# A two-layer hybrid decoder step: gate rows beside the output projection, no row division, weight remainders on VectorE, split mixing steps

## The chip, the core and the metric

The kernel runs on one core of one Trainium2 chip. The metric is the device time of one execution in microseconds (us), the median of several runs. Profiles are of one execution.

## The reference, cut to what matters

1024 prompt tokens and 8 sample tokens go through two layers. Each layer projects the normalised input to four head groups, mixes each in its own way, and follows with an output projection, a squared-ReLU feed-forward and a gated addition (PLE):

```
for l in range(2):
    u = rmsnorm(h) @ w_in                 # 1024 -> 3080, split among the groups
    y_a = rglru(conv4(a_x), gates wr, wi) * gelu(a_g)
    y_b = sliding-window attention(b_q, b_k, b_v), window 128, sinks, rotary
    y_c = hgrn2(c_q, c_f, c_i) chunked, decays per channel; rmsnorm * silu(c_g)
    y_d = mlstm(d_q, d_k, d_v, i, f): logf = log_sigmoid(f); rmsnorm * sigmoid(d_o)
    h += concat(y_a, y_b, y_c, y_d) @ w_out
    h += square(relu(rmsnorm(h) @ w_up)) @ w_down
    h += sigmoid(h @ w_ple_gate) * (p[l] @ w_ple_proj)
```

All is float32, and the eight recurrent states of both token groups are outputs too.

## The kernel before, in words

**Quarters.** Activations lie transposed, channels on the 128 partitions. A layer is worked in two halves of the tokens, which makes four quarters q: q = 0 and 2 have 512 tokens (one tile), q = 1 and 3 have 512 + 8 tokens (two tiles of 260). A quarter is the input projection with the mixing (`mixer`), `wout` (8 units), the feed-forward (`feed`: 32 `up` units, 64 half units `down`) and 8 `ple` units. The planner `blend` mixes the mixing steps of quarter q + 1 into the feed-forward of quarter q by the numbers of `WEIGHT` (a mixing step becomes due after its share of the dense time). The first quarter has no feed-forward before it, so its mixing steps are filled with `ahead` units: the input projection of quarter 1, whose results go to DRAM (`out_e`) and come back by `load` steps later. How many of them follow a step stands in `AFTER`.

**A dense unit.** A float32 product is three fp32r products: hi*hi, lo*hi and hi*lo (lines 644 to 646). One unit multiplies one weight tile of 128x1024 with 8 blocks: 24 matrix products per token tile into one of three PSUM banks `pj`. ScalarE rounds the weights to `w_hi` (`split_hi`, line 1072), GpSimd subtracts to get the remainder `w_lo` (`split_lo`, line 1559), each up to the third weight from the unit's own (`JOBS[x][-1] + 3`). VectorE reads the bank after the unit ("evicts" it) and so frees it.

**Queues.** `ORDER` is one list of steps, `_sequence` turns it into `STEPS`, and every engine walks the same list and issues its own part of each step in this order, so each engine's queue is fixed. A mixing step has a part `pre` (inputs made by VectorE, ScalarE, GpSimd), `pe` (its products) and `post` (what reads them). In `_sequence` the parts `pe` and `post` are held back until after the next dense unit, or until the next mixing step comes. A `down` is half a unit, and it ends the hold as well.

**Steps around the change.** `rows` 0 to 6 (VectorE line 1770 to 1810, ScalarE 1139 to 1150) work out the mLSTM's gate rows on 4 partitions: log-sigmoid, running sums and maxima. `rowsT` brings them across with small products (lines 738 to 754). `conv` is the four-tap convolution (1821 to 1837). `gate` multiplies with the recurrent gate blocks (`mix`, line 728, three PSUM banks of its own; ScalarE's sigmoid, line 1174, frees them), two blocks and so four products of 260 columns per step in quarters 1 and 3. `hE`, `hQ`, `hP` are the HGRN2 chunk: in each of 16 chunks (4 per quarter) seven levels of decays are subtracted, exponentiated and multiplied with q on VectorE and with k on GpSimd. For levels 0 to 5 `diagonal` writes q's part into a block-diagonal tile `q_diag`, two operations of 64 partitions per level, and `hP` multiplies at full height (line 912); level 6 uses two products of 64 rows (line 916). `copied` writes the level products into `att` under a mask (line 2091). `hdiag` takes products of q and k from GpSimd (1577, PE line 871).

In quarter 1 the rows stand in `mixer(1)`, after the output projection of quarter 0; the steps `conv` of quarter 1 already stand beside the units `wout` of quarter 0.

Of the kernel before, what the change touches and what calls it, by code (L numbers as in the profile page):

```python
# [57 lines left out]
for _n, _s in _sizes.items():  # L58
# [10 lines left out]
WEIGHT = dict(rows=0.7, conv=1.0, gate=0.7, lru=1.0, rope=0.7, ropeE=0.7, rot=1.0, vt=0.6, attn=1.6, hprep=1.0, hE=1.2, hQ=0.8,  # L69
              hP=1.3, mc=1.0, mden=1.0, gnorm=0.8, load=0.0, xin=0.3)  # L70
# [6 lines left out]
def mixer(q):  # L77

    b = q % 2
# [7 lines left out]
    o += ([] if ahead else [('conv', q, j, n) for j in range(2) for n in range(2)]) + [('rows', q, 2), ('gate', q, 0)]  # L87
    o += (take(q, 'ag0') if q > 1 else []) + [('rows', q, 3), ('gate', q, 1), ('rows', q, 4)]
    o += (take(q, 'ag1') if q > 1 else []) + [('rows', q, 5), ('lru', q, 0), ('rows', q, 6), ('lru', q, 1), ('rowsT', q)]
# [8 lines left out]
    o += [('vt', q, 1), ('vt', q, 2)] + ([] if ahead else take(q, 'cf0', 'cf1')) + [('hprep', q, 0), ('hprep', q, 1)]  # L98
    o += ([] if ahead else take(q, 'cq0', 'cq1')) + [('hprep', q, 2), ('hdiag', q), ('hprep', q, 3)]
# [6 lines left out]
    if ahead:  # L106
        o += take(q, 'cg0', 'cg1', 'dv0', 'dv1', 'dq0', 'dq1') + [('gnorm', q, 0), ('gfin', q, 0)] + take(q, 'dk0', 'dk1')
        o += [('gfin', q, 1)] + take(q, 'do0', 'do1') + [('vt', q, 3), ('vt', q, 4)]
    else:
        o += take(q, 'cg0') + [('gnorm', q, 0)] + take(q, 'cg1', 'dv0') + [('gfin', q, 0)] + take(q, 'dv1')  # L110
# [7 lines left out]
    return o + [('gnorm', q, 1), ('gfin', q, 2), ('gfin', q, 3)]  # L118
# [20 lines left out]
def blend(mix, ff, spare):  # L139
# [4 lines left out]
    for x in mix:  # L144
# [5 lines left out]
        else:  # L150
# [8 lines left out]
AFTER = {('rows', 1): 2, ('conv', 0, 1): 2, ('conv', 1, 1): 2, ('gate', 0): 1, ('gate', 1): 1, ('rows', 5): 2, ('lru', 1): 2,  # L159
# [4 lines left out]
         ('mc', 0, 0): 1, ('mc', 0, 1): 1, ('mden', 0): 1, ('mden', 1): 1, ('mden', 2): 1, ('gnorm', 1): 1}  # L164


def _order():
# [11 lines left out]
    for q in range(4):  # L179
        ahead = [('load', 1, 'ax0'), ('load', 1, 'ax1')] + [('conv', 1, j, n) for j in range(2) for n in range(2)]  # L180
        for n in range(KT):
            o += [('wout', q, n)] + ([ahead[n]] if q == 0 and n < 6 else [])
# [11 lines left out]
def _sequence():  # L194

    out, held = [], []
    for x in ORDER:
        if x[0] in AUX:
# [3 lines left out]
        elif x[0] in DENSE:  # L202
            out, held = out + [(x, 'dense')] + held, []
        else:
            out, held = out + held + [(x, 'pre')], []
# [10 lines left out]
def _tables():  # L216
# [3 lines left out]
    for x, part in STEPS:  # L220
# [23 lines left out]
        if part == 'pe':  # L244
            if what in ('gate', 'gnorm'):
                names = [x + (i,) for i in range(2)]
            elif what in ('rope', 'rot', 'norm1', 'norm2'):
                names = [x]
            else:
                names = []  # L250
            for name in names:
                mixes[name] = m
                m += n
# [53 lines left out]
def build(nc, x_in, consts, rope_in, par_in, w_in, p_in, kc_in, vc_in, hs_in, cs_in,  # L307
          y_out, e_out, so_out, kv_out, kc_out, vc_out, hp_out, cp_out, hs_out, cs_out):
    with ExitStack() as ctx:
# [96 lines left out]
        rows8, row_z, row_t1, row_t2, row_ln, row_f, row_b = (slot(a) for a in (8, 6, 7, 2, 3, 4, 5))  # L406
        early = flat(6, 2)[:, 0:8 * CH].rearrange("p (n t) -> p n t", n=8)
        q_diag = flat(15, 2)[:, 0:8 * CH].rearrange("p (l j h t) -> p l j h t", l=4, j=2, h=2)
# [142 lines left out]
        def _(sp):  # L551
# [22 lines left out]
            def load(x):  # L574
# [5 lines left out]
                if name == 'ax0':  # L580
                    sp.wait_ge(nm_v, 4)
                elif name == 'gates':
                    sp.wait_ge(mm, SHOT[('wout', 0, KT - 1)] + 1)
                elif name == 'q0':
                    sp.wait_ge(rows_a, 3 * q + 3)
# [17 lines left out]
                if name == 'gates':  # L603
                    sp.dma_start(rows8[0:4, :], dma[0:4]).then_inc(g_ld, 16)
                    sp.dma_start(row_z[0:4, :], dma[32:36]).then_inc(e_ld[n % LOAD_SEMS], 16)
# [24 lines left out]
        def _(pe):  # L630
# [99 lines left out]
            def rows(x):  # L730
                q = x[1]
                pe.wait_ge(rows_a, 3 * q + 3)
# [25 lines left out]
            def gate(x):  # L758
                q, g = x[1:]
                for j in range(2):  # L760
                    pe.wait_ge(conv_v, 2 * q + j + 1)
                    mix(MIX[('gate', q, g, j)], q, pc(q // 2, 'wr' if g == 0 else 'wi', j * P, P), slot(11 + j))
# [11 lines left out]
            def vtrans(x):  # L774
# [10 lines left out]
                if v not in (0,):  # L785
                    pe.wait_ge(vt_c, 5 * q + v)
                for c in range(NC):
                    last = pe.transpose(pm[:, 4, c * P:(c + 1) * P], slot(SLOT[VT[v]])[:, c * CH:(c + 1) * CH], ident)
# [96 lines left out]
            def hP(x):  # L885
                q, c, s = x[1:]
                g = NC * q + c
                if s == 0:
# [11 lines left out]
                    pe.wait_ge(hc_kq, 3 * g + 2)  # L900
                if s == 1:
                    pe.wait_ge(hc_kk, 3 * g + 3)
                    pe.wait_ge(hc_kq, 3 * g + 3)
                    pe.wait_ge(hc_lv, 8 * g + 5)
                if s < 2:
                    for l in (range(4), range(4, 7))[s]:
                        bank, at = LEV_AT[l]
                        el, half = level(l), 1 << l
# [642 lines left out]
        def _(pool):  # L1551
# [11 lines left out]
            def dense(x):  # L1563
                split_lo(JOBS[x][-1] + 3)
# [951 lines left out]
```

## Time and profile before

| | us |
|---|---|
| median of 3 runs (2971.11 to 2977.39) | 2973.47 |
| the profiled execution's own time | 2969.13 |
| its span in the trace | 2966.9 |
| TensorE busy with products | 2818.4 |
| GpSimd busy, of it on `w_lo` | 1440.4, 1051.3 |
| VectorE busy | 1347.5 |
| ScalarE busy | 1114.2 |

Busy time is of the one profiled execution. The granted TensorE clock averages 0.975 of full speed over the span. Engine names in rows: PE is TensorE, DVE is VectorE, ACT is ScalarE, POOL is GpSimd.

### The profile page before, as it was taken

How to read it: one execution, taken by the hardware profiler on the slowest of the kernel's cores; microseconds unless marked ns; L12 is line 12 of the kernel's file. 1: busy time of each engine (PE TensorE's matmuls, PEld its weight loads, DVE VectorE, ACT ScalarE, POOL GpSimd, SP SyncE). 2: the span in 40 equal slices, each digit the busy share in tenths (PEclk: the TensorE clock that was granted, in tenths of full speed). 3: DMA queues.
4: the chain of work that ended last, by engine and by line, in shares of the span. 5: the costliest groups of instructions: out<-in, count | busy, mean ns of one | idle time of the engine just before them, and what ended most of it. 6: DMA issues, size and time to landing. Idle time of an engine off the chain costs nothing.

```text
span 2966.9 us, 43775 instructions
## 1 busy us (share of the span) xinstructions
PE 2818.4 (95%) x17944; PEld 2495.7 (84%) x17944; DVE 1347.5 (45%) x2398; ACT 1114.2 (38%) x1728; POOL 1440.4 (49%) x896
## 2 busy tenths in 40 slices
PE   7998998899989999999999899999999999999998
PEld 6878776677867898989998887878789779999998
DVE  6647346556645545435442266544453423222222
ACT  5442334542333444433332344533333243322222
POOL 3336333445734744446642554434664265555453
PEclk9999999999999999999998999999999899999999
DMA  4322222332232432222222242323222234233232
GB/s 163 111 86 65 86 73 78 109 104 82 79 102 80 136 106 79 85 78 85 81 80 63 72 150 79 107 66 100 85 85 81 65 91 153 93 93 93 92 94 86
DMA packets 85717, 274.20 MB, mean 92 GB/s; under 512 B 9994, under 2 KB 10762, under 8 KB 85520
## 3 DMA queue, kind: packets, MB, share of 16 engines
q1 hardware_dynamic: 71312, 243.23, 26.3%
q10 hardware_dynamic: 14208, 28.18, 2.7%
q8 instruction: 143, 2.34, 0.3%
q14 instruction: 54, 0.44, 0.0%
HBM read 251.31 MB, written 20.06 MB: 91 GB/s over the span
## 4 chain that ended last, share of the span: by engine, by line
PE 78%; DVE 6%; POOL 4%; ACT 3%; issue 2%; DMA 1%; ACTq 0%; SPq 0%; DVEq 0%; POOLq 0%
PE pj L644 23%; PE pj L646 23%; PE pj L645 23%; POOL w_lo L1559 2%; DVE sl L1656 2%; PE pm L728 1%; PE pm L912 1%; POOL m_lo L1629 1%; ACT w_hi L1072 1%; PE pm L993 1%; DMA out_y<-res 1%; PE pm L1012 1%; PE pm L820 1%; DVE wide L2091 0%; PE pm L832 0%
## 5 line engine op out<-in xcount | busy, mean ns | idle before, releaser
L1559 POOL TENSOR_TENSOR w_lo<-w_raw,w_hi 128x1024 fp32r<-128x1024 f32 x428 | 1051.3, 2460 | 1038.5 <-ACT w_hi L1072 1038.0
L644 PE MATMUL pj<-m_hi,w_hi 128*128 128x260 f32 (+1 forms) x2320 | 748.0, 322 | 18.1 <-POOL w_lo L1559 7.5
L646 PE MATMUL pj<-m_hi,w_lo 128*128 128x260 f32 (+1 forms) x2320 | 732.6, 316 | 0.0
L645 PE MATMUL pj<-m_lo,w_hi 128*128 128x260 f32 (+1 forms) x2320 | 732.3, 316 | 0.0
L644 PE MATMUL pj<-hid,w_hi 128*128 128x260 f32 (+1 forms) x1920 | 631.0, 329 | 21.0 <-POOL hid L1622 9.9
L646 PE MATMUL pj<-hid,w_lo 128*128 128x260 f32 (+1 forms) x1920 | 622.3, 324 | 0.0
L1072 ACT ACTIVATE w_hi<-w_raw 128x1024 fp32r<-128x1024 f32 x428 | 447.7, 1051 | 394.9 <-PE pj L646 373.7
L645 PE MATMUL pj<-hid,w_hi 128*128 128x260 f32 (+1 forms) x1536 | 496.6, 323 | 0.0
L644 PEld LDWEIGHTS pj<-m_hi,w_hi 128*128 128x128 f32 x2320 | 442.4, 191 | 55.5 <-POOL w_lo L1559 12.9
L645 PEld LDWEIGHTS pj<-m_lo,w_hi 128*128 128x128 f32 x2320 | 441.7, 190 | 31.5 <-issue 3.4
L646 PEld LDWEIGHTS pj<-m_hi,w_lo 128*128 128x128 f32 x2320 | 441.7, 190 | 28.8
L1656 DVE TENSOR_TENSOR res<-res,pj 128x260 f32<-128x260 f32 (+1 forms) x432 | 219.2, 511 | 465.7 <-PE pj L646 463.7
L644 PEld LDWEIGHTS pj<-hid,w_hi 128*128 128x128 f32 x1920 | 368.0, 192 | 56.0 <-POOL hid L1622 10.7
L646 PEld LDWEIGHTS pj<-hid,w_lo 128*128 128x128 f32 x1920 | 367.1, 191 | 28.9
L1622 POOL TENSOR_TENSOR hid<-hsq,hid 128x520 fp32r<-128x520 f32 (+1 forms) x128 | 170.7, 1333 | 334.2 <-ACT hsq L1465 334.1
L645 PEld LDWEIGHTS pj<-hid,w_hi 128*128 128x128 f32 x1536 | 294.7, 192 | 22.7 <-issue 1.7
L644 PE MATMUL pj<-n_hi,w_hi 128*128 128x512 f32 (+1 forms) x800 | 279.4, 349 | 15.5 <-DVE n_lo L1698 9.7
L2274 DVE SCALAR_TENSOR_TENSOR relu<-pj,nrm 128x260 f32<-128x260 f32 (+1 forms) x192 | 98.4, 515 | 397.9 <-PE pj L646 380.1
L646 PE MATMUL pj<-n_hi,w_lo 128*128 128x512 f32 (+1 forms) x800 | 273.1, 341 | 0.0
L645 PE MATMUL pj<-n_lo,w_hi 128*128 128x512 f32 (+1 forms) x800 | 273.0, 341 | 0.0
L1464 ACT ACTIVATE hid<-relu 128x520 fp32r<-128x520 f32 (+1 forms) x128 | 80.9, 632 | 350.0 <-DVE relu L2274 184.9
L1656 DVE TENSOR_TENSOR sl<-sl 64x128 f32<-64x128 f32 (+6 forms) x370 | 201.1, 555 | 22.9 <-ACT wide L1348 10.5
(318 smaller groups left out, 3254.4 us busy)
## 6 DMA issues: line engine op xcount, KB each, us to landing
w_raw<-in_w SPq DMA_DIRECT2D x428, 512.0 KB, 3.5
out_e<-stage SPq DMA_DIRECT2D x23, 260.0 KB, 3.8
sl<-out_e SPq DMA_DIRECT2D x23, 260.0 KB, 4.0
out_y<-res ACTq DMA_DIRECT2D x16, 260.0 KB, 4.6
out_y<-res ACTq DMA_DIRECT2D x16, 256.0 KB, 4.6
x_b<-in_x SPq DMA_DIRECT2D x4, 520.0 KB, 13.7
res<-in_x ACTq DMA_DIRECT2D x8, 260.0 KB, 4.7
res<-out_y ACTq DMA_DIRECT2D x8, 260.0 KB, 5.4
```

The costliest lines, as they stand in the source:

```text
L644: pe.matmul(out, wh, hi[:, k, c0:c1], start=(k == 0), stop=False)
L645: pe.matmul(out, wh, lo[:, k, c0:c1], start=False, stop=False)
L646: last = pe.matmul(out, wl, hi[:, k, c0:c1], start=False, stop=(k == n - 1))
L728: pe.matmul(pm[:, (m + t) % 3, 0:c1 - c0], lhs, rhs[:, c0:c1], start=True, stop=True).then_inc(mixm, 1)
L820: last = pe.matmul(pm[64 * hh:64 * hh + 64, 4, j * CH:(j + 1) * CH], vb[:, c + h, 64 * hh:64 * hh + 64], pt[:, 2 * hh + j, h, :], start=(h ...
L912: last = pe.matmul(out, el[:, j, :], q_diag[:, l % 4, j], start=True, stop=True)
L1072: act.activation(w_hi[:, j % HI_BUFS, :], w_raw[:, j % RAW_BUFS, :], ACT.Copy).then_inc(hi_made, 1)
L1464: act.activation(hid_hi[:, r, 0:tok], relu[:, r % 2, 0:tok], ACT.Square)
L1559: pool.tensor_tensor(w_lo[:, j % RAW_BUFS, :], w_raw[:, j % RAW_BUFS, :], w_hi[:, j % HI_BUFS, :].bitcast(F32), ALU.subtract).then_inc(lo_ ...
L1622: pool.tensor_tensor(hid_lo[:, r, 0:tok], hsq[:, r % 2, 0:tok], hid_hi[:, r, 0:tok].bitcast(F32), ALU.subtract).then_inc(ff_l, 1)
L1656: return dve.tensor_tensor(o, a, b, op)
L2274: dve.scalar_tensor_tensor(relu[:, r % 2, c0:c1], pj[:, s % BANKS, 0:c1 - c0], 0.0, nrm2[:, c0:c1], ALU.max, ALU.mult).then_inc(ev[s % BAN ...
```

## The change

- **Remainders on VectorE.** `split_lo` goes from GpSimd's queue to VectorE's. There it follows VectorE's part of each dense step, so behind that unit's eviction.
- **Rows of quarter 1.** They move from `mixer(1)` to the units `wout` of quarter 0, beside `conv`, with tiles of their own. `rowsT` stands behind the last `wout` unit.
- **Rows, all quarters.** The reciprocal goes: four operations without it take the place of the four that divided.
- **Chunk.** `q_diag` and `diagonal` go. q's part is multiplied in place, one operation per level, and all levels use two products of 64 rows.
- **Split steps.** `gate` and `gnorm` become one step per block; `vt` alternates between two PSUM banks; the rotary table is loaded later; ScalarE's square of q0 waits for one of two LRU halves.
- **Holding.** Products of a mixing step wait for two whole units (a `down` counts half), or for the next mixing step.
- **Order.** In quarter 0 two `ahead` units move from `conv` to `hdiag`; the units `cq0` and `cq1` stand earlier; weights of the planner change.

```diff
-WEIGHT = dict(rows=0.7, conv=1.0, gate=0.7, ... gnorm=0.8, ...)
+WEIGHT = dict(rows=0.7, conv=1.0, gate=0.5, ... gnorm=0.6, ...)
...
-        o = take(q, 'gates', 'ag0', 'ag1') + [('rows', q, 0), ('rows', q, 1)]
+        o = take(q, 'ag0', 'ag1')
...
+        o += [('gate', q, g, j) for g in range(2) for j in range(2)] + [('lru', q, 0), ('lru', q, 1)]
...
-AFTER = {('rows', 1): 2, ('conv', 0, 1): 2, ('conv', 1, 1): 2, ...
+AFTER = {('rows', 1): 2, ('hdiag',): 2, ('conv', 1, 1): 2, ...
+BESIDE = [[('load', 1, 'gates'), ('load', 1, 'ax0'), ('load', 1, 'ax1')], [('rows', 1, 0), ('conv', 1, 0, 0)],
+          [('rows', 1, 1), ('conv', 1, 0, 1)], [('rows', 1, 2), ('conv', 1, 1, 0)], [('rows', 1, 3), ('conv', 1, 1, 1)],
+          [('rows', 1, 4)], [('rows', 1, 5)], [('rows', 1, 6), ('rowsT', 1)]]
...
+        if late and x[0] not in ('sq', 'resid'):
+            out, held, late = out + held, [], False
...
         elif x[0] in DENSE:
-            out, held = out + [(x, 'dense')] + held, []
+            out.append((x, 'dense'))
+            passed += 0.5 if x[0] == 'down' else 1.0
+            late = passed >= 2.0
...
-                    pe.wait_ge(hc_kq, 3 * g + 2)
+                    pe.wait_ge(hc_kq, 2 * g + 2)
...
-                            if l < 6:
-                                out = pm[:, bank + j, :].rearrange("p (h s) -> p h s", h=2)[:, :, at:at + 64]
-                                last = pe.matmul(out, el[:, j, :], q_diag[:, l % 4, j], start=True, stop=True)
-                                continue
                             for hh in range(2):
                                 r = slice(64 * hh, 64 * hh + 64)
-                                last = pe.matmul(pm[:, bank + hh, j * 256 + at:j * 256 + at + 64], el[r, j, :],
-                                                 el[r, j, half:], start=True, stop=True)
+                                last = pe.matmul(pm[:, bank + hh, j * 256 + at:j * 256 + at + 64], el[r, j, :], odd[r, j],
+                                                 start=True, stop=True)
...
-            def dense(x):
-                split_lo(JOBS[x][-1] + 3)
...
+                    link(dve.scalar_tensor_tensor(f, t2, -1.0, t1, ALU.add, ALU.subtract))
                 elif i == 2:
-                    link(dve.tensor_scalar(t2, t2, -1.0, 1e-30, ALU.add, ALU.max))
-                    link(dve.reciprocal(t2, t2))
+                    link(dve.tensor_scalar(t2, t2, -0.5, 1.5, ALU.mult, ALU.add))
+                    link(tt(f, f, t2, ALU.mult))
+                    link(tt(ln, ln, f, ALU.subtract))
                 elif i == 3:
-                    link(tt(t2, t2, t1, ALU.mult))
-                    link(tt(ln, ln, t2, ALU.mult))
...
-                    for lev in ((0, 1), (2, 3))[g - 1]:
-                        last = diagonal(lev, qs)
+                    for lev in GROUPS[g - 1]:
+                        e1 = halves(level(lev), lev)[1]
+                        last = tt(e1, e1, halves(qs, lev)[1], ALU.mult)
...
-                    diagonal(4, qs)
-                    diagonal(5, qs).then_inc(hc_kq, 1)
...
+            split_lo(1)
             for x, part in STEPS:
+                if x == ('job', 0, 'gates'):
+                    split_lo(3)
                 if x[0] in steps[part]:
                     steps[part][x[0]](x)
+                if part == 'dense':
+                    split_lo(JOBS[x][-1] + 3)
```

## Rows read from the trace of the kernel before

**Rows 1.** The page, busy time of each engine.
```profile
PE 2818.4 (95%) x17944; PEld 2495.7 (84%) x17944; DVE 1347.5 (45%) x2398; ACT 1114.2 (38%) x1728; POOL 1440.4 (49%) x896
```

**Rows 2.** Windows: stretch, length, busy PE, PEld, DVE, ACT, POOL, clock, DMA share, GB/s.
```profile
118.00:310.00 192.00, 169.99 (x1175) 152.52 (x1176) 110.62 (x229) 64.53 (x120) 84.84 (x87) 0.95 0.26 79
424.00:472.00 48.00, 45.61 (x184) 34.92 (x183) 32.03 (x40) 13.18 (x18) 24.35 (x12) 0.96 0.27 88
472.00:548.00 76.00, 59.54 (x259) 46.99 (x260) 43.19 (x64) 42.64 (x63) 29.38 (x14) 0.91 0.31 98
548.00:975.00 427.00, 398.00 (x1972) 317.62 (x1971) 236.88 (x404) 164.39 (x282) 211.26 (x156) 0.98 0.28 89
```

**Rows 3.** Waits of PE: us in total, times, longest.
```profile
PE pm L728 <- ACT sl L1174: 19.4, 5, 10.4
PE pj L644 <- POOL w_lo L1559: 18.3, 14, 3.8
PE pm L912 <- DVE wide L2091: 13.8, 6, 3.5
```

**Rows 4.** Groups of instructions by line: busy us, mean ns, idle before.
```profile
L1559 POOL TENSOR_TENSOR w_lo<-w_raw,w_hi 128x1024 fp32r<-128x1024 f32 x428 | 1051.3, 2460 | 1038.5 <-ACT w_hi L1072 1038.0
```

**Rows 5.** Timeline, DVE: start us, us; 1024 columns, then two three-input operations.
```profile
584.97 1.23 DVE L1656 TENSOR_TENSOR sl<-sl,tiny 128x1024 f32<-128x1024 f32 x1
...
447.14 2.77 DVE L1825 SCALAR_TENSOR_TENSOR sl<-sl,par 128x509 f32<-128x509 f32 x1
...
450.47 0.75 DVE L1825 SCALAR_TENSOR_TENSOR sl<-sl,par 128x510 f32<-128x510 f32 x1
```

**Rows 6.** Timeline, DVE, two output projection units of quarter 0.
```profile
438.23 0.69 DVE L1656 TENSOR_TENSOR res<-res,pj 128x512 f32<-128x512 f32 x1 [2.35 <-PE pj L646]
439.71 0.75 DVE L2250 SCALAR_TENSOR_TENSOR m_lo<-res,par,m_hi 128x512 fp32r<-128x512 f32 x1 [0.79 <-ACT m_hi L1451]
443.81 0.69 DVE L1656 TENSOR_TENSOR res<-res,pj 128x512 f32<-128x512 f32 x1 [2.75 <-PE pj L646]
```

**Rows 7.** Timeline, DVE and ACT: parts of the rows of quarter 1.
```profile
490.30 3.39 DVE L1782 RECIPROCAL sl<-sl 4x520 f32<-4x520 f32 x1
493.72 0.69 DVE L2274 SCALAR_TENSOR_TENSOR relu<-pj,nrm 128x512 f32<-128x512 f32 x1
494.33 1.40 DVE L1656 TENSOR_TENSOR sl<-sl 4x520 f32<-4x520 f32 x2
506.81 1.26 DVE L1792 TENSOR_TENSOR_SCAN sl<-sl,carry 4x512 f32<-4x512 f32 x1
...
521.09 0.63 ACT L1146 ACTIVATE sl<-sl 4x512 f32<-4x512 f32 x1
```

**Rows 8.** Timeline, PE: the waits of gate, rope and hdiag.
```profile
497.44 1.23 PE L728 MATMUL pm<-sl,par 128*128 128x260 f32 x2 [10.45 <-ACT sl L1174]
...
541.33 1.14 PE L728 MATMUL pm<-sl,cst 128*128 128x260 f32 x4 [3.17 <-ACT sl L1212]
...
220.00 3.54 PE L871 MATMUL pm<-cst,wide 128*128 128x2 f32 x16 [2.97 <-POOL wide L1577]
```

**Rows 9.** DVE's groups in 240 to 306 us, the chunks of quarter 0.
```profile
L1656 DVE TENSOR_TENSOR sl<-sl 64x128 f32<-64x128 f32 x32 | 11.0, 344 | 0.4
L1656 DVE TENSOR_TENSOR sl<-sl 128x128 f32<-128x128 f32 x21 | 8.9, 447 | 0.5 <-ACT wide L1348 0.3
L1656 DVE TENSOR_TENSOR sl<-lev,sl 64x128 f32<-64x128 f32 x8 | 7.3, 908 | 2.1 <-PE pm L912 2.0
```

**Rows 10.** Timeline, PE: level products of one chunk, old form and level 6.
```profile
240.57 1.95 PE L912 MATMUL pm<-sl 128*128 128x128 f32 x16
...
248.76 0.66 PE L916 MATMUL pm<-sl 64*128 64x64 f32 x8
```

**Rows 11.** Timeline: first units of quarter 2.
```profile
1090.00 0.80 PE L644 MATMUL pj<-n_hi,w_hi 128*128 128x512 f32 x1
...
1093.87 0.68 DVE L1735 TENSOR_TENSOR sl<-pj,nrm 4x512 f32<-4x512 f32 x1
```

More of the change, by code:

```diff
@@ L68 @@
 NO_PE = ('rows', 'conv', 'lru', 'ropeE', 'hprep', 'hE', 'hQ', 'soft', 'supd', 'sout', 'gfin', 'mprep', 'send')
-WEIGHT = dict(rows=0.7, conv=1.0, gate=0.7, lru=1.0, rope=0.7, ropeE=0.7, rot=1.0, vt=0.6, attn=1.6, hprep=1.0, hE=1.2, hQ=0.8,
-              hP=1.3, mc=1.0, mden=1.0, gnorm=0.8, load=0.0, xin=0.3)
+WEIGHT = dict(rows=0.7, conv=1.0, gate=0.5, lru=1.0, rope=0.7, ropeE=0.7, rot=1.0, vt=0.6, attn=1.6, hprep=1.0, hE=1.2, hQ=0.8,
+              hP=1.3, mc=1.0, mden=1.0, gnorm=0.6, load=0.0, xin=0.3)
 def take(q, *names):
@@ L77, in mixer, with gnorm @@
 def mixer(q):
+    def gnorm(g):
+        return [('gnorm', q, g, j) for j in range(2)]
     b = q % 2
@@ L86, in mixer @@
         o += [('rows', q, 0)] + take(q, 'ax1', *(() if b or q else ('ag0', 'ag1'))) + [('rows', q, 1)]
-    o += ([] if ahead else [('conv', q, j, n) for j in range(2) for n in range(2)]) + [('rows', q, 2), ('gate', q, 0)]
-    o += (take(q, 'ag0') if q > 1 else []) + [('rows', q, 3), ('gate', q, 1), ('rows', q, 4)]
-    o += (take(q, 'ag1') if q > 1 else []) + [('rows', q, 5), ('lru', q, 0), ('rows', q, 6), ('lru', q, 1), ('rowsT', q)]
+    if ahead:
+        o += [('gate', q, g, j) for g in range(2) for j in range(2)] + [('lru', q, 0), ('lru', q, 1)]
+    else:
+        o += [('conv', q, j, n) for j in range(2) for n in range(2)] + [('rows', q, 2), ('gate', q, 0, 0), ('gate', q, 0, 1)]
+        o += (take(q, 'ag0') if q else []) + [('rows', q, 3), ('gate', q, 1, 0), ('gate', q, 1, 1), ('rows', q, 4)]
+        o += (take(q, 'ag1') if q else []) + [('rows', q, 5), ('lru', q, 0), ('rows', q, 6), ('lru', q, 1), ('rowsT', q)]
     o += take(q, 'q0', 'q1', 'k', 'bv') + [('lru', q, 2), ('lru', q, 3), ('lru', q, 4)] if ahead else \
@@ L179, in _order @@
     for q in range(4):
-        ahead = [('load', 1, 'ax0'), ('load', 1, 'ax1')] + [('conv', 1, j, n) for j in range(2) for n in range(2)]
         for n in range(KT):
-            o += [('wout', q, n)] + ([ahead[n]] if q == 0 and n < 6 else [])
+            o += [('wout', q, n)] + (BESIDE[n] if q == 0 else [])
         o += blend(mixer(q + 1), feed(q), 3) if q < 3 else feed(q)
@@ L244, in _tables @@
         if part == 'pe':
[L245 to L252, printed above, removed]
+            if what in ('gate', 'gnorm', 'rope', 'rot', 'norm1', 'norm2'):
+                mixes[x] = m
                 m += n
@@ L758, in gate @@
             def gate(x):
[L759 to L762, printed above, removed]
+                q, g, j = x[1:]
+                pe.wait_ge(conv_v, 2 * q + j + 1)
+                mix(MIX[x], q, pc(q // 2, 'wr' if g == 0 else 'wi', j * P, P), slot(11 + j))
             def rope(x):
@@ L1176, in gate @@
             def gate(x):
[L1177 to L1180 removed]
+                q, g, j = x[1:]
+                take_mix(MIX[x], q, slot(13 + 2 * g + j), ACT.Sigmoid, bias=pc(q // 2, 'br' if g == 0 else 'bi', j))
             def lru(x):
@@ L1641, in _ @@
             steps = {
-                'dense': dict(job=dense, ahead=dense, wout=dense, up=dense, down=dense, ple=dense),
+                'dense': {},
                 'aux': dict(sq=squares, resid=residual, pload=pload, ys=ysplit),
                 'pre': dict(hdiag=hdiag, hE=hE), 'pe': {}, 'post': {}}
-            split_lo(2)
             for x, part in STEPS:
@@ L2000, in hprep @@
                     last.then_inc(hp_v, 1)
-            def diagonal(lev, qs):
-                for hh in range(2):
-                    r = slice(64 * hh, 64 * hh + 64)
-                    last = tt(q_diag[r, lev % 4, :, hh, :].rearrange("p j (n b) -> p j n b", b=1 << lev),
-                              halves(level(lev)[r], lev)[1], halves(qs[r], lev)[1], ALU.mult)
-                return last
             def hE(x):
```

124 lines of the change are left out of this document (63 added, 61 removed).

## The prediction

> **What bounds the kernel now.** I read the page first: TensorE is busy 2818 of 2967 us, the other engines under half [rows 1]. So nearly all of the time is product work that the change leaves alone, and only about 149 us of TensorE idleness and the time at the lower clock can move. The granted clock averages 0.975; a stretch at half speed (1.2 of 2.4 GHz) of length x costs x/2, so the average says that 0.025 x 2967 = 74 us are lost to it. Together 223 us.
>
> Then the windows, to see where this lies. Length less PE busy is 22.0 us in 118 to 310 (attention and chunks of quarter 0), 2.4 in 424 to 472 (its output projection), 16.5 in 472 to 548 (rows, gates, LRU of quarter 1), 29.0 in 548 to 975 (the rest of quarter 1) [rows 2]. One less the clock, times the length, gives 9.6, 1.9, 6.8 and 8.5 us beside them [rows 2].
>
> Then the waits of TensorE, to see on whom: the gate products for the sigmoid 19.4 us, dense products for `w_lo` 18.3, level products for the masked copies 13.8 [rows 3]. In each case the wait is for a queue of one engine that had something else in front, which is what I looked for in the timelines.
>
> **Remainders on VectorE.** 428 operations of 2.46 us leave GpSimd [rows 4]. On VectorE a two-input operation of 1024 columns takes 1.23 us [rows 5], so it gains 428 x 1.23 = 526 us of work. It also loses some: operations with two inputs in SBUF stand still while GpSimd works; 509 columns took 2.77 us and 510 columns, 3 us later, 0.75 [rows 5]. A typical hit is 2.0 us. For the whole I take 190 us from comparing every such operation with the short ones of its form where GpSimd's `w_lo` ran beside it, an estimate; bounds 100 and 260. VectorE ends near 1347 + 526 - 190 = 1680 us, 57%: no bound on average. What counts is its queue. `w_lo` of the unit after next now stands behind the unit's eviction. In a 512-column stage a unit lasts 5.58 us [rows 6], eviction 0.69, `w_lo` 1.23, so TensorE waits as soon as VectorE is more than 5.58 - 0.69 - 1.23 = 3.7 us late. Where this happens I go through one by one below. Elsewhere the 18.3 us of waits for GpSimd mostly go; half of them come back as waits for VectorE: -9, between -18 and +20.
>
> The Trainium skill, "GPSIMD Engine Reference", section "Key points", says that GpSimd shares its SBUF interfaces with VectorE, in contention with VectorE operations that have two SBUF inputs. This speaks against the change as much as for it, since the new `w_lo` is itself such an operation and will hold GpSimd's squares and k products. By the rule alone nothing would be saved on VectorE beyond moving the lock; by the 2.0 us hits above the lock is much longer when GpSimd holds it. The trace agrees that the lock exists, and no run here shows the reverse case.
>
> **Start of quarter 2, a new wait.** Gates, one `ax` unit and the norm's product are followed by an `ax` unit that starts at 1090.0 without a wait. VectorE's gates step waits for the norm and ends at 1093.87 + 0.68 = 1094.5 [rows 11]. Behind it now stands `w_lo` for just that unit: ready at 1095.8, a wait of 5.8 us, and some 3 us of clock after it: +9, between +6 and +12. Quarter 0 has the same order, but `split_lo(3)` is put ahead there: 0.
>
> **Output projection of quarter 0.** One unit's VectorE block lasts from 438.23 to 443.81 - 2.75 = 441.06, 2.8 us, of which 0.79 is a wait for ScalarE that can't be filled [rows 6]; with `w_lo` 4.0 of 5.58. Eight units leave 8 x 1.6 = 12.8 us free. Beside it go `conv`, some 9.5 us without the hits, and the rows: a dozen operations near 0.70, a scan of 1.26 [rows 7], four short scans and small ones, 11.5 us without the reciprocal. That is 21 us into 12.8, and unevenly: adding block by block, the block of unit 3 ends 24.4 us after the end of unit 0 where 22.4 is wanted, unit 4's at 33.4, unit 5's at 41.0, and TensorE waits 2 + 3.5 + 2 us for `w_lo`. After unit 7 `rowsT` comes at once and needs the exponentials of `rows` 6, which ScalarE does behind its own part of unit 7: eviction, two operations (1.3), a table load (1.3) and three at 0.63 [rows 7]: TensorE waits 9 us more. Together +17, between +8 (if the backlog is smaller by the contention gone) and +22.
>
> **Rows, gates and LRU of quarter 1.** The longest single wait: four gate products into three banks; the third sigmoid doesn't come for 10.45 us [rows 8]. Why: the eviction at 493.72 stood behind the reciprocal of 3.39 us and its inputs [rows 7], and ScalarE behind that. All of this goes: the rows are done, and a step has two products. The rope wait of 3.17 [rows 8] goes with the earlier LRU. With two small waits of 1.6 and 0.6 it makes -16; the split steps stand close together at the start of the feed-forward, +3; the 1.3 us wait in the first `up` is covered, -1. With the +17: +3 for the stage 424 to 548, between -10 and +12. Clock: as much comes as goes, 0.
>
> **The gates of quarter 3** have the same wait of 5.6 us (19.4 [rows 3] less 10.45 [rows 8] and three small ones). Reciprocal gone, products split: -5, clock -2.
>
> **Chunks.** In 240 to 306 us VectorE is busy nearly without a break, so the chunk period there (19.3 us) is its own. Of `diagonal` 12 operations per chunk go, at 0.34 to 0.91 [rows 9], 5.6 us; six come, at 0.45 or less [rows 9], 2.4; three half units bring 1.5 `w_lo`, 1.8; GpSimd's hits, about 1.2, go. -2.6 a chunk, 3.5 chunks: -9 of idleness, and in the later quarters, where dense units cover most, -6. `hdiag` in quarter 0: TensorE waits 2.97 us and then runs at half speed [rows 8]; two `ahead` units now stand there: -3 and -4 of clock. Level products: four levels took 1.95 us in 16 records, 0.49 a level, and level 6 in the new form 0.66 [rows 10]. 96 levels x 0.17 = +16 at most; but several in a row share their start and end, so I take +5, between 0 and +16.
>
> By the Trainium skill, "TensorEngine Tiling (Array Packing)", section "Theoretical Speedup", a dimension of 64 packs twice, up to 2x. The level products would halve, 96 x 0.24 = -23. The row of level 6 doesn't show that against the full-height ones, so the sum goes by the rows.
>
> **The rest of quarter 1** has 29 us of idleness in short waits of 2 to 3 us [rows 2]. Rows and `rowsT` no longer take their share of dense time, so each mixing step has about 4% more cover; GpSimd is free for its chunk parts; `vt` needs no emptied bank; `gnorm` is split. The new hold changes little: where one unit or two halves lie between two mixing steps the products come at the next step either way. I take -10 (without the -6 of chunks counted above), clock -4; between 0 and -20. Quarters 2 and 3 likewise: -5. Ends of the feed-forward and PLE, where TensorE waits for GpSimd's squares behind a `w_lo`: -4.
>
> **Sum.** -9 + 9 + 3 - 7 - 15 - 7 + 5 - 14 - 5 - 4 = -44. Of the terms of idleness I have counted several that are also in the waits for `w_lo` (quarter 1 and PLE), about 8, and VectorE at 57% will bring some waits that I can't place, +6: -30. The profiled execution took 2969.1, so 2939; the median of the runs lies 4.3 above it, so 2943 is what I forecast.
>
> **Rivals.**
> *VectorE's queue becomes the bound (slower).* The point is the 3.7 us lateness; in 260-column quarters the margin is 5.7 - 0.4 - 1.2 = 4.1. Place: the output projection and every chunk. For it: VectorE is busy 32.0 of 48 in 424 to 472 [rows 2] without rows and `w_lo`. Against: 45% on average [rows 1]. Price: +22 in the projection, +9 in quarter 2, +2 in each of 16 chunks, and half of the gains kept (-30): 2973 + 33 = 3006 at its worst, typically 2990.
> *Losses and gains cancel.* The projection takes +22 and the short waits of quarters 1 to 3 stay: -30 + 5 + 23 = -2, so 2971.
> *The backlog is absorbed.* If the contention gone leaves the projection at +8 and the short waits go whole: -30 - 9 - 19: 2915.
> *The hold.* That it does next to nothing is part of my forecast and changes no number.
>
> **How the numbers follow.** Forecast 0.55 (2943, own range 2925 to 2964), backlog absorbed 0.17 (2915), cancel 0.10 (2971), VectorE bound 0.18 (2990). The range 2908 to 2988 leaves about 0.1 below and 0.1 above. What a measurement can tell from no change is 0.2%, 6 us. Faster: 0.55 + 0.17 less a little that lies near 2967, 0.71; same 0.10; slower 0.19.
>
> **What would show it.** Right: the wait of gate products for the sigmoid under 5 us; a new wait of 5 to 7 us for `w_lo` on VectorE in the first units of quarter 2; a wait of 6 to 12 us before `rowsT` behind the last `wout` of quarter 0; chunk period of quarter 0 near 17 us; operations of two SBUF inputs at 0.75 where they took 2.77. Wrong: TensorE waiting for VectorE's `w_lo` by over 40 us in total, or PE busy higher by over 15 us through the level products.

## The result and the profile after

The changed kernel takes 2990.76 us (median of 4 runs, 2988.73 to 2993.94) against 2972.62 for the kernel before on the same chip: a ratio of 1.0058, 95% interval 1.0044 to 1.0073. It is slower, by 18 us. The forecast was 2943 in a range up to 2988.

The page after, busy time of each engine, as in [rows 1]:
```profile
span 2989.3 us, 44476 instructions
...
PE 2835.1 (95%) x18328; PEld 2505.4 (84%) x18328; DVE 1576.2 (53%) x2726; ACT 1126.9 (38%) x1736; POOL 420.9 (14%) x468
```
PE busy is up by 16.7 us, but not through more work: the granted clock, averaged over the span, fell from 0.975 to 0.969. At 1.2 GHz the products of 512 columns follow each other at 0.43 us instead of 0.23. Adding the stretches at that clock gives 149 us before and 186 after (27 stretches and 32), which is a loss of 18 us. TensorE's pauses of over 0.5 us sum to 137 us before and 145 after. The change didn't add work to TensorE; it moved pauses, and the clock was low more often.

Windows after, with the columns of [rows 2], over the same steps (each bound shifted to where the step now starts):
```profile
114.00:300.00 186.00, 172.75 (x1321) 156.50 (x1320) 111.95 (x227) 63.05 (x117) 36.78 (x66) 0.95 0.26 83
419.00:484.00 65.00, 48.28 (x214) 36.81 (x214) 44.72 (x83) 23.19 (x32) 5.44 (x4) 0.92 0.27 86
484.00:540.00 56.00, 45.63 (x170) 35.40 (x171) 22.30 (x32) 32.21 (x48) 5.99 (x4) 0.87 0.25 78
540.00:986.00 446.00, 417.45 (x2129) 332.68 (x2128) 257.60 (x442) 168.24 (x285) 81.44 (x101) 0.96 0.29 90
```
Length less PE busy: 13.3 us in attention and chunks of quarter 0 (22.0 before), 16.7 beside the output projection (2.4), 10.4 in gates and LRU of quarter 1 (16.5), 28.6 in the rest of quarter 1 (29.0) at a clock of 0.96 instead of 0.98. The last window is 19 us longer than before: there the prediction had 14 us of gain and more cover.

In quarter 0 the wait before `hdiag` [rows 8] is gone and the clock behind it stays up, the same window before and after:
```profile
222.00:232.00 10.00, 10.00 (x57) 10.00 (x57) 5.00 (x14) 3.34 (x5) 5.87 (x9) 0.63 0.01 2
```
```profile
222.00:232.00 10.00, 10.00 (x86) 10.00 (x86) 7.15 (x17) 3.05 (x4) 4.26 (x8) 1.00 0.39 131
```

Waits of PE, as in [rows 3]: us in total, times, longest.
```profile
PE pj L656 <- DVE w_lo L1658: 29.0, 15, 5.3
PE pm L740 <- ACT sl L1390: 11.5, 5, 3.7
PE pm L740 <- issue: 9.9, 3, 5.5
PE pm L751 <- ACT sl L1159: 8.7, 1, 8.7
PE pm L885 <- POOL wide L1574: 8.6, 2, 4.4
...
PE pm L740 <- ACT sl L1183: 6.0, 2, 4.9
```
The 19.4 us for the sigmoid have shrunk to 6.0. New are 11.5 us for L1390, ScalarE's squares of the group norms, with the 9.9 of "issue", which are three waits at the first half of a group norm (2.0, 5.5 and 2.4 us; "issue" stands where the profile shows no releaser); the kernel before waited 3.0 us there, with 1.8 of "issue" in all. Line 740 (728 before) is the helper `mix`, which multiplies for gates, group norms and rotations alike, and L1183 (L1174 before) is the helper by which ScalarE reads the products of gates and group norms. Taken by step, from the traces, the pauses of over 0.5 us at the gates sum to 15.9 us before and 8.7 after, those at the group norms to 8.1 and 21.4. The new waits foreseen are all here. PE and DVE, timeline, beside the output projection, before `rowsT`, and at the gates of quarter 2 [rows 11]:
```profile
443.16 0.50 PE L656 MATMUL pj<-hid,w_hi 128*128 128x512 f32 x1 [0.95 <-DVE w_lo L1658]
...
449.75 0.50 PE L656 MATMUL pj<-hid,w_hi 128*128 128x512 f32 x1 [0.75 <-DVE w_lo L1658]
...
458.71 0.50 PE L656 MATMUL pj<-hid,w_hi 128*128 128x512 f32 x1 [3.13 <-DVE w_lo L1658]
...
466.24 0.50 PE L656 MATMUL pj<-hid,w_hi 128*128 128x512 f32 x1 [1.69 <-DVE w_lo L1658]
...
480.79 0.27 PE L751 MATMUL pm<-cst,sl 4*128 4x4 f32 x1 [8.72 <-ACT sl L1159]
...
1103.40 0.68 DVE L1741 TENSOR_TENSOR sl<-pj,nrm 4x512 f32<-4x512 f32 x1 [10.81 <-ACT nrm L1117]
...
1106.08 0.79 PE L656 MATMUL pj<-n_hi,w_hi 128*128 128x512 f32 x1 [5.29 <-DVE w_lo L1658]
```
The contention left as predicted. Groups, `n_lo` and the sums of 512 columns in the kernel before:
```profile
L1656 DVE TENSOR_TENSOR sl<-sl 128x512 f32<-128x512 f32 x36 | 45.4, 1266 | 0.8
...
L1698 DVE SCALAR_TENSOR_TENSOR n_lo<-res,par,n_hi 128x512 fp32r<-128x512 f32 x16 | 24.9, 1558 | 7.9 <-ACT n_hi L1118 6.3 <-ACT n_hi L1496 1.6
```
and after, answering to [rows 4, 5], with `w_lo` on VectorE ahead of them:
```profile
L1658 DVE TENSOR_TENSOR w_lo<-w_raw,w_hi 128x1024 fp32r<-128x1024 f32 x428 | 540.4, 1264 | 48.4 <-ACT w_hi L1080 48.3
...
L1705 DVE SCALAR_TENSOR_TENSOR n_lo<-res,par,n_hi 128x512 fp32r<-128x512 f32 x16 | 12.0, 748 | 3.1 <-ACT n_hi L1507 2.0 <-ACT n_hi L1126 1.1
...
L1663 DVE TENSOR_TENSOR sl<-sl 128x512 f32<-128x512 f32 x36 | 26.5, 740 | 0.8
```

### The profile page after: what moved, and what is told of

The parts are those of the page before. It is cut to its first block, busy times and chain, and to the rows that moved or that the text cites. A ratio compares the mean times of both kernels' runs of the same rounds, so it can differ in the third digit from the quotient of the medians.

```text
span 2989.3 us, 44476 instructions
## 1 busy us (share of the span) xinstructions
PE 2835.1 (95%) x18328; PEld 2505.4 (84%) x18328; DVE 1576.2 (53%) x2726; ACT 1126.9 (38%) x1736; POOL 420.9 (14%) x468
## 4 chain that ended last, share of the span: by engine, by line
PE 70%; DVE 5%; ACT 2%; DMA 2%; issue 2%; POOL 1%; ACTq 0%; SPq 0%; POOLq 0%; DVEq 0%
PE pj L656 21%; PE pj L658 21%; PE pj L657 21%; DMA sl<-in_rope 1%; PE pm L925 1%; DVE w_lo L1658 1%; PE pm L740 1%; DVE sl L1663 1%; ACT sl L1278 1%; DMA out_y<-res 0%; PE pm L1001 0%; DVE relu L2272 0%; DVE tiny L1928 0%; PE pm L1020 0%; DVE sl L1926 0%
## 5 line engine op out<-in xcount | busy, mean ns | idle before, releaser
L656 PE MATMUL pj<-hid,w_hi 128*128 128x260 f32 (+1 forms) x1920 | 633.1, 330 | 21.2 <-DVE w_lo L1658 10.6
L1658 DVE TENSOR_TENSOR w_lo<-w_raw,w_hi 128x1024 fp32r<-128x1024 f32 x428 | 540.4, 1264 | 48.4 <-ACT w_hi L1080 48.3
L656 PEld LDWEIGHTS pj<-hid,w_hi 128*128 128x128 f32 x1920 | 367.9, 192 | 58.8 <-DVE w_lo L1658 14.1
L1619 POOL TENSOR_TENSOR hid<-hsq,hid 128x520 fp32r<-128x520 f32 (+1 forms) x128 | 172.0, 1344 | 1737.4 <-ACT hsq L1476 1737.4
L656 PE MATMUL pj<-n_hi,w_hi 128*128 128x512 f32 (+1 forms) x800 | 282.7, 353 | 19.4 <-DVE w_lo L1658 10.3
L656 PEld LDWEIGHTS pj<-n_hi,w_hi 128*128 128x128 f32 x800 | 153.9, 192 | 42.4 <-DVE w_lo L1658 12.4
```

The source lines that it names most:

```text
L656: pe.matmul(out, wh, hi[:, k, c0:c1], start=(k == 0), stop=False)
L1619: pool.tensor_tensor(hid_lo[:, r, 0:tok], hsq[:, r % 2, 0:tok], hid_hi[:, r, 0:tok].bitcast(F32), ALU.subtract).then_inc(ff_l, 1)
L1658: dve.tensor_tensor(w_lo[:, j % RAW_BUFS, :], w_raw[:, j % RAW_BUFS, :], w_hi[:, j % HI_BUFS, :].bitcast(F32), ALU.subtract).then_inc(lo_m ...
```

## The experiments

All times are medians in us. Each kernel was timed beside runs of the kernel before (medians 2971.7 to 2974.2), and the ratio with its 95% interval is to those.

### One part undone at a time

**Old hold.** `passed` and `late` go, `out, held = out + [(x, 'dense')] + held, []` comes back.

> The changed kernel with the old hold alone: products of a mixing step follow the next dense unit or half again. By the order of steps 57 of 227 products come half a unit or a whole one earlier. Theory H (the new hold costs time: a product that comes a unit later makes the next step's inputs late, and steps meet back to back): 2979, about 12 us less than the 2990.8 of the changed kernel, with the gaps of gate 1, of both square-root steps of the group norms and of the attention steps smaller. Rival S (the hold is next to nothing, as the prediction has it): within 3 us of 2990.8. Rival C (the longer cover is what carries short waits): 2997 or more.

2996.24, ratio 1.0071 (1.0058 to 1.0085). Rival C came nearest: the new hold doesn't cost. By the medians it saves 5 us, but this interval and that of the changed kernel (1.0044 to 1.0073) overlap.

**Remainders back on GpSimd.**
```
+            def dense(x):                       # gpsimd
+                split_lo(JOBS[x][-1] + 3)
-                if part == 'dense':             # vector
-                    split_lo(JOBS[x][-1] + 3)
```

> The changed kernel with the remainders w_lo back on GpSimd, behind each dense step as before, and nothing else undone. Theory V (VectorE's queue with w_lo is what made the kernel slower): 2970 to 2978, the 29 us of waits for w_lo on VectorE gone and few on GpSimd in their place. Rival G (the move pays by itself through the contention it removes, and something else costs): 3000, with operations of two SBUF inputs at 2.77 again and waits of TensorE for GpSimd back at 18 us or more.

2991.60, ratio 1.0065 (1.0052 to 1.0078): no difference to the changed kernel. Neither theory; in this kernel the move is worth nothing. Beside joined steps it is worth something (below).

**Rows of quarter 1 back in its mixing.**
```
-BESIDE = [[load gates, ax0, ax1], [rows 0, conv], ... [rows 6, rowsT]]
+BESIDE = [[load ax0], [load ax1], [conv], [conv], [conv], [conv], [], []]
```

> The changed kernel with rows and rowsT of quarter 1 back in the mixing of quarter 1, in their old tiles and with the old order of loads; the rows without division stay. Theory R (the output projection of quarter 0 pays 19.5 us and later steps give back all of it or more): within 4 us of 2990.8, the stage of the projection shorter by some 18 us and the stage after it longer by as much. Rival (the backlog beside the projection is lost for good): 2975.

2988.54, ratio 1.0050 (1.0037 to 1.0063): as theory R had it. In the trace the projection is 18.1 us shorter and the feed-forward with quarter 1's mixing 21.5 longer, 13.8 of it up to the first rope step, where the longest wait of a gate product is 7.6 us instead of 4.9.

**`w_lo` ahead of the eviction.** `split_lo` is called before a dense step's VectorE part instead of after it.

> The changed kernel with w_lo of the unit after next put ahead of VectorE's part of a dense step (its eviction) instead of behind it; ScalarE has its w_hi by then. Theory Q (what w_lo costs is its place behind evictions that wait): the 5.5 us wait at the gates of quarter 2 and its clock go, the waits in the output projection of quarter 0 fall from 7.2 to 4 us: 2976. Rival (evictions come 1.2 us later and VectorE's mixing steps with them, which costs as much): 2988 to 2993.

3044.17, ratio 1.0241 (1.0227 to 1.0255). Both wrong by far. The wait at the gates of quarter 2 did go, but VectorE now stood for `w_hi` with evictions behind it. Waits of that kernel, DVE, then PE:
```profile
DVE w_lo L1658 <- ACT w_hi L1080: 616.9, 292, 10.1
...
PE pj L656 <- DVE sig L1663: 39.0, 13, 3.5
```
Nearly all of the loss is in the PLE stages of quarters 1 and 3 (22 and 26 us). One PLE unit spans two weights, so `w_hi` of the next one may come later there than elsewhere; but those of quarters 0 and 2 span two weights as well and lost nothing (55.7 us each, from 56.5 and 55.9), so why these two stages lose is not shown.

**Cache loads behind the rotary table.**
```
-    o += [('rope', q, 0)] + ([('kvload', q)] if b else []) + [('rope', q, 1), ('rope', q, 2)]
+    o += [('rope', q, 0), ('rope', q, 1), ('rope', q, 2)] + ([('kvload', q)] if b else [])
```

> The changed kernel with the loads of the sample key and value caches (ScalarE's queue of DMAs, in quarters 1 and 3) put behind the load of the rotary table instead of ahead of it. Theory T (the later table load stands behind two slow loads, and VectorE waits 15.8 us for it in two places): the table lands within 5 us again as in the kernel before, the 3.94 us gap at the second rotation of quarter 1 goes, and the time is 2983, 7 us less. Rival (rotations and attention of quarter 1 are late for another reason): 2989 to 2992 with the same gaps.

2992.04, ratio 1.0057 (1.0041 to 1.0074). The mechanism is there, its price isn't. The table's DMA from issue to landing, min, median, max, in the changed kernel:
```profile
DMA to landing us min/median/max: 3.9/12.5/23.2
```
VectorE's wait for it there:
```profile
DVE sl L1663 <- DMA sl<-in_rope: 15.8, 2, 8.7
```
and the landing in this kernel:
```profile
DMA to landing us min/median/max: 3.9/4.0/4.2
```
The step from the second rotation to attention gets 5.6 us shorter, but the rope steps just ahead of it 6.6 us longer, in part at the lower clock.

**Gate and group norm steps joined.** Both blocks' inputs, then both blocks' products, the planner's weights 0.7 and 0.8 for the pair:
```
+        elif x[0] in ('gate', 'gnorm') and x[3] == 1:
+            out, held = out + [(x, 'pre')], [held[0], (x, 'pe'), held[1], (x, 'post')]
```

> The changed kernel with the two blocks of each gate and group-norm step done together again (inputs of both, then products of both), with the weights 0.7 and 0.8 of the planner for the pair; the rest stays. By the order of steps 12 split steps of quarters 1 to 3 have no dense unit between their inputs and their products, where the kernel before had 2. Theory B (split steps meet back to back, the second one pushes the first one's products out uncovered): 2978, 13 us less, gaps of gate and gnorm near 5 us in sum instead of 20. Rival (whole steps wait as long, now for the sigmoids): 2988 to 2995.

**2951.47**, ratio 0.9922 (0.9906 to 0.9938). Joining takes 39 us off the changed kernel, three times what theory B gave it, and makes of an 18 us loss a 22 us gain: this is the cause. What happens at a split step, in the changed kernel, group norm of quarter 1, PE and ACT:
```profile
835.84 0.60 PE L939 MATMUL pm<-qe,h_st 128*128 128x128 f32 x4
836.37 0.66 PE L943 MATMUL pm<-wide,vc 128*64 128x128 f32 x8
836.96 0.71 PE L948 MATMUL pm<-vc,ktok 128*128 128x128 f32 x4
843.18 2.07 PE L740 MATMUL pm<-sl,cst 128*128 128x260 f32 x4 [5.51 <-issue]
...
841.61 0.37 ACT L1373 ACTIVATE sl<-pm 128x256 f32<-128x256 f32 x1
842.06 0.34 ACTq L1389 DMA_DIRECT2D out_hp<-h_st  x1
842.45 0.64 ACT L1390 ACTIVATE sl<-sl 128x520 f32<-128x520 f32 x1 [0.47 <-ACT sl L1373]
```
The chunk's last products end at 837.7. The group norm's first product needs the square at 842.45, which needs ScalarE's copy of the chunk. No dense unit stands between, because the arrival of the second half of the step pushes the first half's products out. TensorE stands still for 5.5 us, and then its clock is low (granted 0.71 from 843 to 849). With the steps joined, the same place in PE's timeline has dense products in between, and the first of the group norm's has no wait in front:
```profile
819.20 1.22 PE L956 MATMUL pm<-vc,ktok 128*128 128x128 f32 x4
...
824.12 1.48 PE L748 MATMUL pm<-sl,cst 128*128 128x260 f32 x6
```
By step, the pauses at the group norms sum to 7.5 us with the steps joined, from 21.4; those at the gates to 9.0, from 8.7. So what the joining took away are the group norms' waits, and two products a step instead of four gained the gates nothing. No run joins only one of the two kinds of step.

### The chunk and the division on the kernel before

> The kernel before with the chunk's change alone: no block-diagonal tile, one multiplication per level in place, all levels by two products of 64 rows. Theory D (the chunk change gains, as predicted): 2960 to 2965, the 9 us of quarter 0's chunks and little elsewhere, TensorE work unchanged. Rival L (products of 64 rows cost clock or time in quarters 1 to 3, which the changed kernel shows as half clock in the chunks): 2980.

2956.63, ratio 0.9939 (0.9923 to 0.9955): 17.6 us gained, more than predicted. Windows over the chunks of quarter 0, before and with this change:
```profile
240.00:312.00 72.00, 57.94 (x469) 54.72 (x468) 55.87 (x128) 15.77 (x31) 39.37 (x55) 0.95 0.21 65
```
```profile
240.00:300.00 60.00, 54.89 (x538) 51.91 (x537) 44.83 (x106) 16.36 (x32) 38.38 (x55) 0.97 0.25 71
```
VectorE works 11.0 us less and TensorE's idleness falls from 14.1 to 5.1. The level products cost nothing: four levels of one chunk took 1.95 us in 16 products [rows 10], and here
```profile
238.43 2.00 PE L911 MATMUL pm<-sl 64*128 64x64 f32 x32
```

> The kernel before with the gate rows without division alone. By the prediction's step most of the 10.5 and 5.6 us waits for the sigmoid come from the reciprocal of 3.39 us and what is in its row: if that is right, 2963; if the four products into three banks make the wait by themselves, 2970 to 2972.

2975.16, ratio 1.0002 (0.9990 to 1.0014): nothing. The two multiplications in place of the reciprocal of 3.39 us [rows 7] took as long, 1.72 us each with GpSimd's `w_lo` beside them where such an operation took 0.70 [rows 7], and the wait for the sigmoid is as before [rows 3, 8]. DVE's timeline with this change:
```profile
494.99 3.44 DVE L1656 TENSOR_TENSOR sl<-sl 4x520 f32<-4x520 f32 x2
```
PE's waits with it:
```profile
PE pm L728 <- ACT sl L1174: 17.4, 5, 10.6
```

### Why the split costs

**Planned in pairs.** The weights of the joined kernel, without its line in `_sequence`: every other step stands where it stands there, and the only difference is that the second half pushes out the first half's products.

> The changed kernel with split gate and group-norm steps, but planned as pairs: every other step stands where it does in the run with joined steps (2951.5), and only the second step's arrival pushes out the first one's products. Theory B (back to back meeting costs): 2975 to 2990, near the changed kernel. Rival P (what costs is where the planner puts the other steps, through weights of 0.5 and 0.6 for each half): 2952 to 2958.

2985.36, ratio 1.0041 (1.0028 to 1.0054): theory B. So 34 of the 39 us are the pushing out itself, and 5 are left for the planner's places. Waits of PE for the group norm's squares, here and in the joined kernel:
```profile
PE pm L746 <- ACT sl L1396: 14.3, 5, 6.1
...
PE pm L746 <- issue: 8.8, 4, 2.4
```
```profile
PE pm L748 <- ACT sl L1398: 3.6, 2, 3.1
```
That is 20 us more of waiting there, with 195 us at the lower clock against 141.

**The split alone on the kernel before**, weights 0.5 and 0.6.

> The kernel before with gate and gnorm as one step per block, weights 0.5 and 0.6, and nothing else. Theory B (the split costs by itself, by its order): 2990 to 3010. If it costs only together with the rows beside the projection and with w_lo on VectorE: 2970 to 2978. As predicted (two products a step, so no wait for the third sigmoid): 2962.

2991.20, ratio 1.0064 (1.0050 to 1.0078): 17 us lost, and the longest wait for a sigmoid is still 10.5 us, since in the old order too the halves' products stand together:
```profile
PE pm L729 <- ACT sl L1174: 16.0, 3, 10.5
...
PE pm L729 <- issue: 10.5, 3, 6.2
PE pm L729 <- ACT sl L1379: 9.7, 5, 3.0
```

### What the hold and VectorE's remainders are worth

> The run with joined gate and group-norm steps (2951.5), with w_lo back on GpSimd besides. It prices the move to VectorE without the split's waits. If it is worth what the first comparison showed (2991.6 against 2990.8): within 4 us of 2951.5. If the predicted gain of 15 to 20 us through contention and waits was hidden under the split's: 2965. If VectorE's queue costs: 2940.

> Joined gate and group-norm steps with the old hold. If the hold is worth what it was beside split steps (5.4 us): 2957. If it only served to cover split steps: 2951. If it costs with joined steps: 2945.

> Joined steps, w_lo on GpSimd, old hold: the fourth corner of a table of two edits. Theory I (the two edits pay only together, since the fuller queue of VectorE makes inputs late and a longer hold covers that): near 2960 or below, so that with w_lo on GpSimd the new hold costs or is worth nothing. Rival (the hold is worth the same 24 us wherever w_lo is made): 2994.

| steps joined | old hold | new hold |
|---|---|---|
| `w_lo` on GpSimd | 2981.28 (ratio 1.0023, 1.0013 to 1.0032) | 2969.71 (0.9986, 0.9978 to 0.9995) |
| `w_lo` on VectorE | 2975.67 (1.0006, 0.9998 to 1.0014) | 2951.47 (0.9922, 0.9906 to 0.9938) |

With GpSimd the hold gains 12 us, with VectorE 24; the move gains 6 with the old hold and 18 with the new. Together 30, where the sum of each alone is 17: both pay, and each makes the other pay more. The ratios give the same. The theory that they pay only together is too strong, and the rival that the hold is worth 24 anywhere is wrong. The waits for `w_lo` are the same on both engines beside the new hold (22.6 us on GpSimd, 23.0 on VectorE); what shrank with the move there, by the profiled executions, is the wait before `rowsT`, 15.0 to 8.7 us, and quarter 0's mixing by 11.5 (the one with GpSimd was 7 us above its kernel's median). With split steps the hold gained 5 and the move 1. A hold of two units can't cover a product that is pushed out by the next half step.

**On the kernel before: `w_lo` alone, then with the chunk change** (and with `w_lo` ahead of VectorE's part at the gates).

> The kernel before with the remainders w_lo moved to VectorE alone. Theory V (the move gains, and the split hid it): 2950 to 2958, some 18 us less, TensorE's waits for GpSimd near none and operations of two SBUF inputs at 0.75. Rival (it gains only with the chunk change, because VectorE is full in the chunks without it): 2968 to 2978, with chunk gaps of quarter 0 larger than 15 us.

> The kernel before with the chunk change and w_lo on VectorE, w_lo put ahead of VectorE's part at the gates of every quarter. If the two gains add up: 2974 - 17.6 - 18 = 2938. If they overlap: 2950. If w_lo costs in this order: 2960.

2982.22, ratio 1.0030 (1.0019 to 1.0041), and 2968.28, ratio 0.9982 (0.9972 to 0.9992). In the old order the move costs 10 us alone (7 of them the stage of quarter 2's gates) and 12 beside the chunk change (2968.3 against the 2956.6 of that change alone), there with the stage of the gates repaired. In both traces the stretch of quarter 1 from its first attention step to its first chunk is longer, by 19 us and by 18, and PE waits for VectorE's mixing steps; of `w_lo` alone (the kernel before waited 3.5 us there):
```profile
PE pm L832 <- DVE sl L1652: 12.0, 6, 2.8
```

### Repairs

**Joined steps, rows of quarter 1 in its mixing, `w_lo` ahead at the gates only.**

> Joined gate and group-norm steps, rows of quarter 1 back in its mixing, and w_lo ahead of VectorE's part at the gates of every quarter (not at other units). From 2951.5: rows -2, the 5.5 us wait at the gates of quarter 2 with its clock -7: 2943. If the rows beside the projection free cover for quarter 1 now that the steps are joined: 2950.

2951.58, ratio 0.9924 (0.9913 to 0.9936). The stage of quarter 2's gates is 7.3 us shorter, but the projection and quarter 1 together are 6.6 longer: beside joined steps, having the rows beside the projection is worth that much.

**Three repairs.** Joined steps, the cache loads behind the table, `w_lo` ahead at the gates, and
```
-          [('rows', 1, 4)], [('rows', 1, 5)], [('rows', 1, 6), ('rowsT', 1)]]
+          [('rows', 1, 4), ('rows', 1, 5)], [('rows', 1, 6)], [('rowsT', 1)]]
```

> Joined steps, the rows of quarter 1 kept beside the projection but one unit earlier at the end (rows 4 and 5 at one unit, 6 at the next, rowsT behind the last), the cache loads behind the rotary table, w_lo ahead of VectorE's part at the gates. From 2951.5: the 8.9 us wait before rowsT falls to 3 and its clock (-8), quarter 2 gates -7, second rotation of quarter 1 -6: 2931. If each repaired wait comes back as the next one: 2945 to 2950.

2940.35, ratio 0.9887 (0.9871 to 0.9902). 11 of the hoped for 20 us: the stage of the gates 7.3 shorter, first rope step to attention 8.9, the projection's end 3.9 (the wait before `rowsT` is 4.8 instead of 8.7), and the other 9 came back elsewhere.

**Those, with `cq0` and `cq1` back behind `hprep` 0 and 1.**

> The fastest kernel so far (2940.4) with the units cq0 and cq1 back behind hprep 0 and 1. The gaps at hdiag were 4.6 and 4.3 us in quarters 2 and 3 of the changed kernel and 3.1 and 2.9 in the kernel before: if the place of these units made the difference, 2936; if not, 2940.

**2932.28**, ratio 0.9858 (0.9843 to 0.9873), the fastest. So the change's new place for these units cost some 8 us by medians, 3.2 in the profiled executions. The gaps before `hdiag` fell, as hoped, from 4.4 and 4.2 us to 3.2 and 2.9 in quarters 2 and 3. They are a part of it at most: in the profiled executions quarter 2's stage is 2.9 us shorter and quarter 3's 0.7 longer, while quarter 0's mixing, where these units moved too and `hdiag` waits in neither kernel, is 3.7 shorter.

## Why the prediction was wrong

The whole, step by step along kernels that ran: 2973.9 before, -17.6 by the chunk, then +25.0 by what remains of the change with joined steps, `w_lo` on GpSimd and the old hold (2981.3), -29.8 by the hold and `w_lo` on VectorE (2951.5), +39.3 by the split (2990.8). The 25 of the remainder were not taken apart by runs and stay open. By the traces of the kernels at its two ends, +25 in the output projection and -24 in the gates after it cancel, and most of it lies in the rest of quarter 1 (+19) and in quarter 0's mixing (+5). Where VectorE makes `w_lo`, the four repairs took 19 us off the whole. If the 7 that the stage of the gates gave back belong to `w_lo`, 12 are left for the order of the cache loads, the place of `rowsT` and that of `cq0` and `cq1`, which belong to the remainder.

- **The step that failed: split steps.** The prediction has two products a step as a gain, inside the -16 of quarter 1 and the -7 of quarter 3, `gnorm` inside the -14, and charges +3 for steps that stand close together. It measured +39 in the changed kernel, 34 of them by the second half pushing out the first one's products, and +17 on the kernel before. The error was to count products per step and not what stands between a step's inputs and its products. By the order of steps 12 halves of quarters 1 to 3 have no dense unit between, where 2 steps had none before, and in quarter 0 it is 4 against 0; it could have been read before the run from `blend` and `_sequence`.
- **"The new hold changes little."** It moved 5 us in the changed kernel, as said, but for no reason that the prediction gave: beside joined steps it is worth 24, and the split took most of that away. That the joined kernel's 2951 lies in the forecast's own range (2925 to 2964) is luck: 24 of hold that were put at nothing stand against 25 of remainder that weren't foreseen.
- **Waits for `w_lo`, -9.** They are 29.0 us on VectorE against 18.3 on GpSimd [rows 3]: +11 instead, below the 40 that was set as the sign of a bound. Only 3 of the 11 are the move's: the changed kernel with `w_lo` on GpSimd waits 25.8 us for it.
- **Contention, -190 us of VectorE.** Right in kind and near in size: with joined steps VectorE was busy 1259.9 with `w_lo` on GpSimd and 1575.0 with 540.9 us of it on VectorE, so 226 were saved. 1680 was forecast for the whole, 1576 came, in part through the chunk change, which alone took 11.0 us off VectorE in quarter 0. For the time this bought little: the move costs 10 us on the kernel before, gains 1 in the changed kernel and 18 with joined steps.
- **Gates of quarter 2, 5.8 us and clock, +9.** Measured 5.3 to 5.5, stage +7.0; the repair gave 7.3 back. Right.
- **Output projection, 2 + 3.5 + 2 us and 9 before `rowsT`, +17.** Measured 1.0, 0.8, 3.1, 1.7 and 8.7; from the first product of the projection to the first of the feed-forward it is +17.3. Right.
- **Gates and LRU of quarter 1, -16.** The stage after the projection gave 17.9 back up to the first rope step: right in size, and the part of its reason that held is that the rows are gone from there. Taking out the reciprocal alone does nothing, since what took its place lasted as long (the run without division has the same 10.6 us wait), and two products a step did nothing for the gates. In quarter 3 the wait of the gates fell from 5.4 to 1.1 us, as forecast; the run without division took 2.0 of that.
- **Chunks, -9 and -6; `hdiag` -7; level products +5.** The chunk change gave -17.6, the level products 0. The chunk period of quarter 0 is 17.5 us, from 19.1. `hdiag` of quarter 0, which the term was for, gained as forecast: its wait of 2.97 us is gone, and so is the low clock behind it (windows above). But quarter 0 up to the output projection is only 4.9 us shorter, where the chunk change alone makes it 12.7 shorter; joining the steps gives 8.9 back there. In quarters 2 and 3 the waits of `hdiag` grew from 3.0 and 2.8 us to 4.4 and 4.2, and moving `cq0` and `cq1` back undid most of it.
- **Rest of quarter 1, -14, quarters 2 and 3, -5.** The other sign: the last window above is 19 us longer. Joining the steps gives 9.9 us of it back. Another part is a transfer that the prediction left out, the rotary table behind the cache loads in ScalarE's queue.
- **Rival "VectorE's queue becomes the bound", 2990.** Its number was hit by luck and its mechanism is refuted: VectorE is busy 53%, moving `w_lo` off it changes nothing here, and joining the steps, with VectorE's load as it is, takes the time to 2951.

## What to carry to other kernels

When a step is split, look at what stands between the inputs and the products of each half; where the next half pushes the first one out, the split removes cover, whatever it does for buffers. Price an order rule (here the hold) by counting the steps it moves, and test parts in pairs: a load put on an engine and the slack that bears it can be worth nothing or negative one by one. A pause costs its length and then the clock after it: joining the steps took away 24 us of pauses and 45 us at the lower clock, which is worth up to another 22 (part of the time at that clock is pause itself; the two profiled executions differ by 41).

## What the runs showed of the hardware

- A product of 64 rows and 64 columns took half the time of one of 128 rows and 128 columns: 32 of the first took 2.00 us, 16 of the second 1.95, both with the granted clock at 1.00. The useful products were done in the same time, so the 2x of packing two row halves, weighed in the prediction, doesn't show.
- A load of the rotary table (520 KB) lands in 4.0 us, and in 22.1 (median of two) behind two loads of 512 and 508 KB in the same queue, though these alone would be some 8 us by the same rate, an estimate. Why it takes longer no run here tells.
- `w_lo` on GpSimd slowed VectorE much (`n_lo` 1558 ns, 748 without it). `w_lo` on VectorE slowed GpSimd less, and not all its operations: squares of 512 columns 1318 ns before, 1344 after; products of 128 columns 496 and 563; `y_lo` of 520 columns 1451 and 1847. In all, GpSimd without `w_lo` was busy 389 us before and 421 after.
